# A layer with a gathered expert mixer: more row buffers in memory that lies idle

## The chip, the core and the metric

The kernel runs on one core of a Trainium2 chip. Its engines are TensorE (PE in the profile), VectorE (DVE), ScalarE (ACT), GpSimd (POOL) and SyncE (SP). Sixteen DMA engines carry data between HBM and the on-chip memory (SBUF). The metric is the device time of one execution in microseconds (us), the median of several.

## What is computed

One layer over 512 latent tokens of width 1024 with 256 context tokens. First comes a token mixer (a two-way state-space scan and a short convolution, with common projections in and out), then a mixer that fetches experts. This second part is what the change is about:

```python
def block(xb):                                        # 128 tokens
    q = (xb @ w_q).reshape(T, PEER_HEADS, 2, PEER_HALF)
    s = jnp.einsum('thpd,hpnd->thpn', q, keys)
    sv, si = lax.top_k(s, PEER_TOPK)                  # 16 of 128 keys, twice a head
    cand = sv[:, :, 0, :, None] + sv[:, :, 1, None, :]
    cv, ci = lax.top_k(cand.reshape(T, PEER_HEADS, -1), PEER_TOPK)
    eid = i1 * PEER_N_KEYS + i2                       # 16 experts of 16384 per head
    g = jax.nn.softmax(cv, axis=-1)
    u = jnp.take(u_tab, eid, axis=0)
    act = jax.nn.gelu(jnp.einsum('thkd,td->thk', u, xb))
    return jnp.einsum('thk,thkd->td', g * act, jnp.take(v_tab, eid, axis=0))
```

Every token thus fetches 8 x 16 = 128 experts, each a row u and a row v of 1024 float32 values. The layer's output is the residual stream plus the normed, scaled result.

## The kernel before

Everything lives in one array, `arena`, 196 KiB in each of 128 partitions, and `at(k, ...)` names a piece that begins at KiB k. Pieces are used again once their first contents are dead.

The 512 tokens are four tiles `t` of 128. The table `uv_tab` holds u and v of an expert side by side (8 KB). A **row** `n` of the program is one indirect DMA (L714, issued by POOL): each partition holds one token and fetches that token's k-th expert, so a row moves 128 x 8 KB = 1 MB. There are NPK = 512 rows, 128 for each tile, in a fixed order, and two rows make a **pair** j (256 pairs; 64 to a tile). Row n lands in slot n % 6 of the six 8-KiB buffers `gslot`.

What is done with a pair is written out by hand in lists that each engine follows in order (`rows_in_turn` builds them). DVE waits for the two rows and multiplies u with the token (L1886, twice), then does the pair's share of ranking work for rows to come, then adds the even row's v, weighted, to `vacc` (L1903; L1900 for a tile's first). ACT turns the products into weights (L1363, L1368) and makes a diagonal matrix of the odd row's weight (L1376). PE multiplies the odd row's v by it (L1081). A slot is free when its row's v is used: POOL waits for DVE's `row_added` (even rows) or PE's `row_multiplied` (odd rows) before it issues the row six later.

Ranking turns scores into expert numbers. Its unit is a group g: two heads of one tile, 32 rows, 16 pairs. 40 pieces of ranking are spread over the pairs before (`rank_at`), and group g is done by pair (g - 2) * 16 + 12, four pairs ahead of its first row.

From pair 25 to about pair 105 the second half of the token mixer (tiles 2 and 3) runs between the pairs as side work (`pe_side`, `act_side`, `dve_side`): projections, convolution, norms. Its weights come on SP's queue (L593) through a ring `wring` of four 8-KiB slots, then the query weights of tiles 2 and 3. SP stores finished tiles at the end of its list (L596).

Pieces that the change touches: `rows` (KiB 180 to 196: four vectors of the modulation, spread over all partitions by a DMA on ACT's queue, L1247), `qt` and `qTt` (152 to 160), `scur` (104 to 120: scores, eight units that tiles 2 and 3 use a second time), `h2s[0]` (128: the experts' input of tiles 0 and 1), `x1[0]` (32: their residual), `wring` (0 to 32).

Of the kernel before, what the change touches and what calls it, by code (L numbers as in the profile page):

```python
# [6 lines left out]

# [8 lines left out]
ACT = mybir.ActivationFunctionType  # L16
AX = mybir.AxisListType.X

P = 128
# [9 lines left out]
def build(nc, x, ctx_in, rows_a, rows_b, w_ada, w_in, w_dt, conv_w, dt_bias, a_log, d_skip, w_out, w_q, keys,  # L29
# [193 lines left out]
    act_side[p].append(("n1", NA + 1))  # L223
    both_pairs = set()
# [22 lines left out]

    def rows_in_turn(first, side):
        seq = list(first)
        for j in range(NBT):  # L250
            if j and j % BT == 0:
                seq.append(("vs", j // BT - 1))
            seq.append(("pk", j))
            seq += side[j]
            g = j // BP + 2
            if g < len(groups):
                if j % BP == 11:
                    seq.append(("rank", g))
                if j % BP == 12:
                    seq.append(("norm", g))  # L260
# [48 lines left out]
    with ExitStack() as stack:  # L309
# [62 lines left out]
        scur = at(104, NUA, 4, NKEYS)  # L372
        qt, qTt = at(152, 2, 512), at(156, 2, 4, P)
        gslot = [at(k, 2 * D) for k in (88, 96, 56, 64, 72, 80)]
        NGS = len(gslot)
        vbuf, vacc = at(160, D), at(164, D)
# [80 lines left out]
        s_fss, s_froot, s_fin, s_out = sem("out_squares"), sem("out_root"), sem("out_ready"), sem("out_stored")  # L457
# [56 lines left out]
        def landed(eng, n):  # L514
            eng.wait_ge(s_gsl[n % NGS], 16 * (n // NGS + 1))

        def row_u(n):
            return gslot[n % NGS][:, 0:D]

        def row_v(n):  # L520
            return gslot[n % NGS][:, D:2 * D]

# [48 lines left out]
        def _(sp):  # L571
# [22 lines left out]
            for t in range(LT):  # L594
                sp.wait_ge(s_fin, t + 1)
                sp.dma_start(out[0, t * P:(t + 1) * P, :], x1t[t]).then_inc(s_out, 16)  # L596
            sp.wait_ge(s_out, 16 * LT)
# [3 lines left out]
        def _(pool):  # L601
# [97 lines left out]
            for n in range(NPK):  # L699
                t, k = n // NE, n % NE  # L700
                if n % TOP == 0:
                    h = n // TOP
                    pool.wait_ge(s_eid, h + 1 if h < 2 else h // 2 + 2)
                if n in (2, 4):
                    pool.wait_ge(s_wou, n // 2)
                elif n in (3, 5):
                    await_filled(pool, ("wa", 1, 1, 1 if n == 3 else 0))
                if n >= NGS:
                    last = n - NGS
                    if by_pe(last):  # L710
                        pool.wait_ge(s_peused, pe_rows[last + 1])
                    else:
                        pool.wait_ge(s_vadd, dve_rows[last + 1])
                nc.gpsimd.indirect_dma_start(  # L714
                    gslot[n % NGS], None, uv_tab[0], bass.IndirectOffsetOnAxis(eid[t % 2][:, k:k + 1], 0)
                ).then_inc(s_gsl[n % NGS], 16)
# [390 lines left out]
        def _(act):  # L1107
# [200 lines left out]
            sc_early(1, 0)  # L1308
            def queries_T(m):

                for h in range(2):
                    ps = await_bank(act, ("h2T", m, h))
                    release(A(h2T[:, m % NA, 4 * h:4 * h + 4, :].rearrange("p k t -> p (k t)"), ps[:, :], ACT.Copy),
                            ("h2T", m, h))

            def query_half(m, q4, i):
                if i:
                    u = units.index((m, q4))
                    ps = await_bank(act, ("q", m, q4))
                    if u >= 2:  # L1320
                        await_filled(act, unit_name("qT", u - 2))
                    release(A(qt[:, u % 2], ps[:, :], ACT.Copy), ("q", m, q4))
# [8 lines left out]
            def scores(m, q4):  # L1331
                ps = await_bank(act, ("s", m, q4))
                u = units.index((m, q4))
                if u >= NUA:
                    act.wait_ge(s_cv, max(g for g in range(len(groups)) if groups[g][0:2] == units[u - NUA]) + 1)
                release(A(scur[:, u % NUA].rearrange("p i n -> p (i n)"), ps[:, :], ACT.Copy), ("s", m, q4))
# [11 lines left out]
            def first_scores(i):  # L1348
                ps = await_bank(act, ("s0", i))
                release(A(scur[:, 0, 2 * i:2 * i + 2].rearrange("p i n -> p (i n)"), ps[:, 0:WCOL], ACT.Copy), ("s0", i))  # L1350
# [65 lines left out]
            parts = {"h2T": queries_T, "q": query_half, "qT": query_T, "s": scores, "rank": gates,  # L1416
# [10 lines left out]
        def _(dve):  # L1427
# [340 lines left out]
            def modulated(m, n=None):  # L1768
                if m <= NA and n != 1:
                    dve.wait_ge(s_xr, m + 1)  # L1770
                    cols = slice(m, m + 1) if m < NA else slice(NA, LT)
# [46 lines left out]
            def rank(g):  # L1818
# [6 lines left out]
                yield from top16([scur[:, units.index((t, q4)) % NUA, first + l] for l in lists], [sv[:, l] for l in lists],  # L1825
# [169 lines left out]
```

## Time and profile before

| | us |
|---|---|
| median of 3 runs (1949.28 to 1954.58) | 1953.84 |
| the profiled execution | 1944.81 |
| its span, first to last instruction | 1943.1 |
| DVE busy in the span | 1472.9 (76%) |
| PE busy | 1464.8 (75%) |
| POOL busy | 899.3 (46%) |
| ACT busy | 509.1 (26%) |

The rows run from 510.8 us (first issue) to about 1931 us. The granted TensorE clock is 0.879 of full speed over the span. DMA share in the profile is the mean busy share of the 16 DMA engines. It goes a little above 1, since a packet is counted from its start to its end and the next one starts some nanoseconds earlier.

### The profile page before, as it was taken

Reading aid. Unit: us, or ns where it says so; the run is one execution under the profiler, and the core shown is the slowest. Engines: PE = TensorE matmul, PEld = TensorE weight load, DVE = VectorE, ACT = ScalarE, POOL = GpSimd, SP = SyncE. Lnnn points to the kernel's source line nnn. Section 1 sums busy time; section 2 is a strip of 40 time slices with the busy share of each in tenths; the row PEclk is TensorE's granted clock in tenths of the full one; section 3 lists DMA queues with packets and bytes.
Section 4 is the critical chain, followed back from the end, with each engine's and each line's share of the span. In section 5 each row is a group of like instructions: output and inputs, shape, how many; then the busy total and the mean of one; then the engine's idle time right before and its main releaser. Section 6 shows DMA issues by size and latency. Waiting matters only on the chain.

```text
span 1943.1 us, 15795 instructions
## 1 busy us (share of the span) xinstructions
PE 1464.8 (75%) x4607; PEld 850.0 (44%) x4607; DVE 1472.9 (76%) x2802; ACT 509.1 (26%) x1428; POOL 899.3 (46%) x658
## 2 busy tenths in 40 slices
PE   8999998889868888877777777768655555655564
PEld 4565586668735555554454333434311111211111
DVE  1655367784696878878977898878888898898876
ACT  3100220121243244213321532223222222222222
POOL 0778513330254444443444355435555555555553
PEclk9999999999978999998899898877888777677877
DMA  8443321125599999999999999999999999999997
GB/s 331 151 151 130 114 75 51 65 77 226 222 387 413 420 420 400 401 402 402 417 416 421 400 419 421 408 399 399 407 415 406 419 412 390 413 415 417 416 422 295
DMA packets 90795, 649.38 MB, mean 334 GB/s; under 512 B 10445, under 2 KB 10837, under 8 KB 12629
## 3 DMA queue, kind: packets, MB, share of 16 engines
q0 software_dynamic: 76448, 555.78, 70.2%
q1 hardware_dynamic: 13376, 90.25, 11.9%
q10 hardware_dynamic: 885, 2.34, 0.3%
q8 instruction: 38, 0.62, 0.1%
q14 instruction: 48, 0.39, 0.1%
HBM read 646.21 MB, written 2.11 MB: 334 GB/s over the span
## 4 chain that ended last, share of the span: by engine, by line
DMA 35%; PE 31%; DVE 19%; issue 7%; ACT 3%; POOL 3%; DVEq 0%; SPq 0%; POOLq 0%; ACTq 0%
DMA arena<-in_peer_uv,arena 35%; PE bank L782 10%; PE bank L1081 9%; DVE arena L1886 5%; DVE arena L1903 4%; POOL arena L714 3%; PE bank L971 3%; PE bank L819 2%; PE bank L737 2%; DVE arena L1662 1%; PE bank L1024 1%; ACT smalls L1376 1%; ACT arena L1368 1%; PE bank L1002 1%; PE bank L922 1%
## 5 line engine op out<-in xcount | busy, mean ns | idle before, releaser
L714 POOL DMA_INDIRECT arena<-in_peer_uv,arena x512 | 700.8, 1369 | 766.3 <-DVE arena L1903 471.3
L1081 PE MATMUL bank<-arena,smalls 128*128 128x512 f32 x1056 | 677.1, 777 | 426.7 <-ACT smalls L1376 426.6
L1886 DVE CUSTOM_DVE_ANT_0 arena<-arena 128x1024 f32<-128x1024 f32 x512 | 620.7, 1223 | 174.1 <-DMA arena<-in_peer_uv,arena 172.9
L1081 PEld LDWEIGHTS bank<-arena,smalls 128*128 128x128 f32 x1056 | 224.1, 231 | 800.1 <-ACT smalls L1376 602.0
L782 PE MATMUL bank<-arena 128*128 128x256 f32 (+1 forms) x1216 | 335.5, 433 | 4.6 <-ACT arena L1146 3.6
L1903 DVE SCALAR_TENSOR_TENSOR arena<-arena 128x1024 f32<-128x1024 f32 x244 | 311.9, 1278 | 34.7 <-ACT arena L1368 32.0
L1363 ACT ACTIVATE arena<-arena 128x2 f32<-128x2 f32 x256 | 52.1, 203 | 947.4 <-DVE arena L1886 947.3
L782 PEld LDWEIGHTS bank<-arena 128*128 128x128 f32 x1216 | 235.7, 195 | 108.3 <-issue 82.5
L1368 ACT ACTIVATE arena<-arena 128x1 f32<-128x1 f32 x512 | 123.0, 287 | 8.5
L1024 PE MATMUL bank<-arena 128*128 128x256 f32 x480 | 108.8, 380 | 0.0
L1376 ACT ACTIVATE smalls<-ident,arena 128x128 f32<-128x128 f32 x264 | 105.1, 401 | 8.4
L1024 PEld LDWEIGHTS bank<-arena 128*128 128x128 f32 x480 | 91.2, 191 | 22.9 <-issue 12.0
L679 POOL TENSOR_TENSOR arena<-early,smalls 128x512 f32<-128x512 f32 x32 | 40.6, 1289 | 103.3 <-PE bank L896 77.1
L631 POOL TENSOR_TENSOR arena<-arena,cs 128x2048 f32<-128x2048 f32 x16 | 57.7, 3608 | 33.6 <-PE bank L790 26.1
L1519 DVE TENSOR_SCALAR arena<-bank,early 128x512 f32<-128x512 f32 (+1 forms) x28 | 18.4, 692 | 70.7 <-PE bank L782 70.7
L1501 DVE SCALAR_TENSOR_TENSOR arena<-bank,early,arena 128x496 f32<-128x496 f32 (+1 forms) x112 | 62.6, 621 | 0.6
L1002 PE MATMUL bank<-arena 128*128 128x256 f32 x256 | 58.9, 384 | 0.0
L819 PE MATMUL bank<-arena 128*128 128x256 f32 x256 | 57.9, 383 | 0.0
L1002 PEld LDWEIGHTS bank<-arena 128*128 128x128 f32 x256 | 49.8, 195 | 15.1 <-issue 9.0
L971 PE MATMUL bank<-arena 128*128 128x256 f32 x256 | 56.0, 379 | 0.0
L819 PEld LDWEIGHTS bank<-arena 128*128 128x128 f32 x256 | 49.2, 193 | 10.1 <-issue 3.7
L971 PEld LDWEIGHTS bank<-arena 128*128 128x128 f32 x256 | 48.4, 190 | 6.5
(259 smaller groups left out, 1292.3 us busy)
## 6 DMA issues: line engine op xcount, KB each, us to landing
arena<-in_w_in SPq DMA_DIRECT2D x40, 1024.0 KB, 5.8
arena<-in_w_ada POOLq DMA_DIRECT2D x16, 1024.0 KB, 5.1
arena<-in_w_out SPq DMA_DIRECT2D x16, 1024.0 KB, 9.3
arena<-in_peer_w_q SPq DMA_DIRECT2D x16, 1024.0 KB, 9.2
arena<-in_w_ada SPq DMA_DIRECT2D x8, 1024.0 KB, 10.6
arena<-in_peer_uv,arena POOLq DMA_INDIRECT x512, 9.1
arena<-in_x SPq DMA_DIRECT2D x4, 512.0 KB, 12.1
arena<-row_scratch ACTq DMA_DIRECT2D x1, 2048.0 KB, 10.6
```

Source lines behind the costliest of these rows:

```text
L714: nc.gpsimd.indirect_dma_start(gslot[n % NGS], None, uv_tab[0], bass.IndirectOffsetOnAxis(eid[t % 2][:, k:k + 1], 0)).then_inc(s_gsl[n % N ...
L782: last = mm(dst, w[:, k, j * P:(j + 1) * P], hT(k), start=(k == 0), stop=(k == KD - 1))
L819: last = mm(ps[:, i * WCOL:(i + 1) * WCOL], hT_tile(halves[half][i], k), w[:, k, :], start=(k == 0), stop=(k == KD - 1))
L971: last = mm(ps[:, i * WCOL:(i + 1) * WCOL], src, w[:, k, :], start=(k == 0), stop=(k == KD - 1))
L1002: last = mm(ps[:, i * WCOL:(i + 1) * WCOL], src, w[:, k, :], start=(k == 0), stop=(k == KD - 1))
L1024: last = mm(ps[:, i * WCOL:(i + 1) * WCOL], h2T[:, m % NA, k, :], w[:, k, :], start=(k == 0), stop=(k == KD - 1))
L1081: last = mm(acc[h][:, :], diag[:, k % NDG], row_v(n)[:, h * 512:(h + 1) * 512], start=first, stop=last_one)
L1368: A(wexp[:, k + i:k + i + 1], gate[t % 2][:, k + i:k + i + 1], ACT.Copy, scale=gelu[:, k + i:k + i + 1]).then_inc(s_wexp, 1)
L1376: A(diag[:, r % NDG], ident[:], ACT.Copy, scale=wexp[:, k + i:k + i + 1]).then_inc(s_diag, 1)
L1501: return V.scalar_tensor_tensor(out=d, in0=s, scalar=w, in1=d, op0=ALU.mult, op1=ALU.add)
L1886: V.tensor_tensor_reduce(row_u(n), row_u(n), h2[t], 1.0, 0.0, ALU.mult, ALU.add, dots[:, k:k + 1]).then_inc(s_dot, 1)
L1903: V.scalar_tensor_tensor(out=vacc, in0=row_v(n), scalar=w, in1=vacc, op0=ALU.mult, op1=ALU.add).then_inc(s_vadd, 1)
```

## The change

Slots are no longer n % 6. A queue of slots is worked out ahead of time: a row takes the slot that has waited longest, and a slot of idle memory joins at a given row (and in two cases leaves again).

| slot | KiB | what lay there | joins at row | leaves at row | POOL waits once, at the joining row, for |
|---|---|---|---|---|---|
| S_ROWS | 188 | two vectors of `rows` | 24 | 170 | `h2` of tiles 0 and 1 made |
| S_QT | 152 | `qt`, `qTt` | 68 | 200 | scores of the last unit of tiles 0 and 1 |
| S_SCUR | 104 | scores of tile 0 | 100 | - | the ranking of tile 0 |
| S_ROWS | 188 | two vectors of `rows` | 216 | - | `h2` of tiles 2 and 3 made |
| S_H2 | 128 | `h2s[0]` | 276 | - | tiles 0 and 1 finished |
| S_X1 | 32 | `x1[0]` | 282 | - | tiles 0 and 1 stored |
| S_W0, S_W1 | 0, 8 | query weights | 302, 308 | - | PE's use of these weights |

So there are 7 slots from row 24, 8 from 68, 9 from 100, 8 from 170, 7 from 200, 8 from 216, 9 from 276, 10 from 282, 11 from 302 and 12 from 308 on.

Three things follow in the code. Vectors in S_ROWS are fetched a second time for tiles 2 and 3 (`late_modulation`, 1 MB, on ACT's queue at pair 90). Ranking ends earlier by half the slots: group g is done at pair (g - 1) * 16 - slots // 2 - 1, so up to three pairs earlier than before. The scores of tile 2 get a piece of their own (KiB 136), and those of tile 3 take the place of tile 1's.

```diff
+    slot_comes = {24: S_ROWS, 68: S_QT, 100: S_SCUR, 216: S_ROWS, 276: S_H2, 282: S_X1, 302: S_W0, 308: S_W1}
+    slot_goes = {170: S_ROWS, 200: S_QT}
+    order, last_row, uses = deque(range(SLOTS)), {}, {}
+    for n in range(NPK):
+        if n in slot_comes:
+            order.appendleft(slot_comes[n])
+        if n in slot_goes:
+            order.remove(slot_goes[n])
...
+        slot = order.popleft()
+        order.append(slot)
...
+    rank_end_at = {g: (g - 1) * BP - slots_at[(g - 1) * 2 * BP] // 2 - 1 for g in range(2, len(groups))}
...
-        end = (g - 2) * BP + 12
-        begin = max(0, end - BP, ready.get(groups[g][0:2], 0))
+        end = rank_end_at[g]
+        begin = max(rank_end_at.get(g - 1, 0), end - BP, ready.get(groups[g][0:2], 0))
...
-        gslot = [at(k, 2 * D) for k in (88, 96, 56, 64, 72, 80)]
+        gslot = [at(k, 2 * D) for k in (88, 96, 56, 64, 72, 80, 188, 152, 104, 128, 32, 0, 8)]
...
-                if n >= NGS:
-                    last = n - NGS
...
+                if n in slot_comes:
+                    if slot == S_ROWS:
+                        pool.wait_ge(s_h2, NA if n // NE < 1 else LT)
...
+                    elif slot == S_H2:
+                        pool.wait_ge(s_fin, NA)
+                    elif slot == S_X1:
+                        pool.wait_ge(s_out[0], 16 * NA)
...
+                if prior_row[n] is not None:
+                    row_done(pool, prior_row[n])
...
+            def late_modulation():
+
+                row_done(act, last_before[S_ROWS])
+                act.dma_start(late_rows, row_scratch[2 * KD:4 * KD].rearrange("(a r) p -> a (r p)", a=1)
+                              .partition_broadcast(P)[:, 0]).then_inc(s_rowb, 16)
```

On POOL, rows 271 to 276 before: each waits for the use of the row six earlier, and row 272 also for its group's expert numbers.

```order
L714 DMA arena<-in_peer_uv,arena 128x2048 [waits row_multiplied]
L714 DMA arena<-in_peer_uv,arena 128x2048 [waits row_added,expert_ids_ready]
L714 DMA arena<-in_peer_uv,arena 128x2048 [waits row_multiplied]
L714 DMA arena<-in_peer_uv,arena 128x2048 [waits row_added]
L714 DMA arena<-in_peer_uv,arena 128x2048 [waits row_multiplied]
L714 DMA arena<-in_peer_uv,arena 128x2048 [waits row_added]
```

The same six rows in the changed kernel, where a slot joins at row 276 (`out_ready` is DVE's word that a tile is finished):

```order
L758 DMA arena<-in_peer_uv,arena 128x2048 [waits row_multiplied]
L758 DMA arena<-in_peer_uv,arena 128x2048 [waits row_added,expert_ids_ready]
L758 DMA arena<-in_peer_uv,arena 128x2048 [waits row_multiplied]
L758 DMA arena<-in_peer_uv,arena 128x2048 [waits row_added]
L758 DMA arena<-in_peer_uv,arena 128x2048 [waits row_multiplied]
L758 DMA arena<-in_peer_uv,arena 128x2048 [waits out_ready]
```

The order of the rows is the same; row 276 waits for the former owner of its memory and for no earlier row, and row 282 likewise for the landing of the stores of tiles 0 and 1 (`out0_stored`).

On ACT before, pair 91, the side work behind it (L1259) and the beginning of group 7's exponential (L1357):

```order
L1363 ACTIVATE arena<-arena 128x2 [waits dot_done]
L1368 ACTIVATE arena<-arena 128x1 [waits gates_ready,gelu_ready]
L1368 ACTIVATE arena<-arena 128x1
L1376 ACTIVATE smalls<-ident,arena 128x128 [waits row_multiplied,weights_ready]
L1259 ACTIVATE arena<-bank,scss 128x256 [waits bank2_free,bank3_full]
L1259 ACTIVATE arena<-bank,scss 128x256
L1357 ACT_TABLE_LOAD
```

On ACT in the changed kernel, pair 90 and what follows it, up to the same exponential (L1409 there):

```order
L1415 ACTIVATE arena<-arena 128x2 [waits dot_done]
L1420 ACTIVATE arena<-arena 128x1 [waits gates_ready,gelu_ready]
L1420 ACTIVATE arena<-arena 128x1
L1428 ACTIVATE smalls<-ident,arena 128x128 [waits row_multiplied,weights_ready]
L1356 DMA arena<-row_scratch 128x2048 [waits row_multiplied]
L1409 ACT_TABLE_LOAD
L1409 ACTIVATE smalls<-smalls 128x32 [waits candidates_ranked]
```

The second fetch of the vectors (L1356) is new and stands behind pair 90's weights, and the exponential has moved from behind pair 91 to behind pair 90.

## Rows read from the trace of the kernel before

**Rows 1.** The page: DMA by slice (tenths, GB/s), chain of waits, costliest groups.

```profile
DMA  8443321125599999999999999999999999999997
GB/s 331 151 151 130 114 75 51 65 77 226 222 387 413 420 420 400 401 402 402 417 416 421 400 419 421 408 399 399 407 415 406 419 412 390 413 415 417 416 422 295
...
DMA 35%; PE 31%; DVE 19%; issue 7%; ACT 3%; POOL 3%; DVEq 0%; SPq 0%; POOLq 0%; ACTq 0%
...
L714 POOL DMA_INDIRECT arena<-in_peer_uv,arena x512 | 700.8, 1369 | 766.3 <-DVE arena L1903 471.3
```

**Rows 2.** Busy time by stretch; last two columns are DMA share and GB/s.

```profile
core 0: us, PE busy (x) PEld busy (x) DVE busy (x) ACT busy (x) POOL busy (x), PEclk, DMA share, GB/s
520.00:590.00 70.00, 55.07 (x175) 33.42 (x174) 62.93 (x134) 27.64 (x70) 38.51 (x25) 0.85 0.98 391
590.00:750.00 160.00, 130.42 (x476) 88.04 (x475) 120.20 (x241) 54.35 (x145) 71.24 (x53) 0.93 1.01 421
750.00:1000.00 250.00, 198.88 (x647) 127.80 (x646) 212.53 (x431) 75.05 (x225) 101.70 (x83) 0.91 0.99 405
1000.00:1240.00 240.00, 175.69 (x510) 97.53 (x508) 193.33 (x384) 73.17 (x218) 114.96 (x87) 0.92 1.01 416
1240.00:1440.00 200.00, 141.70 (x375) 76.27 (x376) 170.12 (x333) 61.05 (x178) 101.24 (x73) 0.81 1.00 402
1440.00:1900.00 460.00, 262.99 (x362) 82.03 (x360) 396.39 (x752) 115.68 (x380) 257.95 (x182) 0.76 1.00 413
```

**Rows 3.** Waits of POOL's queue from 590 us on: total us, times, longest.

```profile
POOL arena L714 <- DVE arena L1903: 453.0, 220, 6.9
POOL arena L714 <- PE bank L1081: 158.0, 136, 5.1
```

**Rows 4.** Two late spells of DVE in windows of 10 us, columns as in Rows 2.

```profile
750.00:760.00 10.00, 10.00 (x39) 7.24 (x37) 8.04 (x20) 3.09 (x15) 3.85 (x4) 0.93 1.00 412
760.00:770.00 10.00, 7.45 (x26) 4.48 (x24) 9.97 (x20) 5.68 (x13) 6.01 (x4) 1.00 0.84 329
...
1610.00:1620.00 10.00, 5.88 (x8) 2.06 (x8) 9.89 (x21) 2.17 (x8) 3.67 (x2) 0.66 0.87 340
1620.00:1630.00 10.00, 3.97 (x8) 1.35 (x8) 8.68 (x21) 5.03 (x11) 7.15 (x5) 1.00 0.93 362
1630.00:1640.00 10.00, 4.05 (x5) 1.67 (x6) 9.90 (x17) 2.17 (x8) 4.47 (x3) 0.77 1.01 405
1640.00:1650.00 10.00, 5.67 (x9) 1.85 (x8) 9.18 (x20) 2.17 (x8) 5.57 (x4) 0.84 1.01 422
```

**Rows 5.** POOL's and DVE's instructions in that second spell (start, us).

```profile
1608.49 0.95 POOL L714 DMA_INDIRECT arena<-in_peer_uv,arena  x1 [2.18 <-PEq L1090]
1614.09 1.69 POOL L714 DMA_INDIRECT arena<-in_peer_uv,arena  x1 [4.66 <-DVE arena L1900]
1617.97 1.99 POOL L714 DMA_INDIRECT arena<-in_peer_uv,arena  x1 [2.19 <-PE bank L1081]
...
1608.83 1.23 DVE L1914 TENSOR_TENSOR arena<-arena 128x1024 f32<-128x1024 f32 x1 [3.75 <-ACTq L1385]
```

**Rows 6.** Issue to landing of L714's rows: 590 to 750, 1000 to 1240, 1440 to 1900.

```profile
DMA to landing us min/median/max: 8.1/11.5/17.4
...
DMA to landing us min/median/max: 6.5/9.2/15.8
...
DMA to landing us min/median/max: 6.2/9.0/10.6
```

**Rows 7.** DMA issues on the page: KB each, us to landing.

```profile
arena<-in_w_in SPq DMA_DIRECT2D x40, 1024.0 KB, 5.8
...
arena<-row_scratch ACTq DMA_DIRECT2D x1, 2048.0 KB, 10.6
```

**Rows 8.** Late steady state: DVE's wait for a row, within one pair.

```profile
1898.86 1.23 DVE L1886 CUSTOM_DVE_ANT_0 arena<-arena 128x1024 f32<-128x1024 f32 x1 [0.71 <-DMA arena<-in_peer_uv,arena]
```

**Rows 9.** The store of tile 1 (issue, then landing) and DVE's first product of row 272.

```profile
1305.50 0.34 SPq L596 DMA_DIRECT2D out<-arena  x1
...
DMA to landing us min/median/max: 8.8/8.8/8.8
...
1318.77 1.21 DVE L1886 CUSTOM_DVE_ANT_0 arena<-arena 128x1024 f32<-128x1024 f32 x1
```

More of the change, by code:

```diff
@@ L8 @@
+from collections import deque
 from contextlib import ExitStack
@@ L223, in build @@
     act_side[p].append(("n1", NA + 1))
+    act_side[90].append(("rows",))
     both_pairs = set()
@@ L246, in build @@
         dve_rows.append(dve_rows[-1] + (not by_pe(n)))
+    SLOTS = 6
+    S_ROWS, S_QT, S_SCUR, S_H2, S_X1, S_W0, S_W1 = range(SLOTS, SLOTS + 7)
+    slot_comes = {24: S_ROWS, 68: S_QT, 100: S_SCUR, 216: S_ROWS, 276: S_H2, 282: S_X1, 302: S_W0, 308: S_W1}
+    slot_goes = {170: S_ROWS, 200: S_QT}
+    slot_of, slot_uses, prior_row, slots_at, last_before = [], [], [], [], {}
+    order, last_row, uses = deque(range(SLOTS)), {}, {}
[4 more added lines that the diff above has]
+            order.remove(slot_goes[n])
+            last_before[slot_goes[n]] = last_row[slot_goes[n]]
+        slot = order.popleft()
+        order.append(slot)
+        uses[slot] = uses.get(slot, 0) + 1
+        slot_of.append(slot)
+        slot_uses.append(uses[slot])
+        prior_row.append(last_row.get(slot))
+        slots_at.append(len(order))
+        last_row[slot] = n
+    rank_end_at = {g: (g - 1) * BP - slots_at[(g - 1) * 2 * BP] // 2 - 1 for g in range(2, len(groups))}
+    rank_done = {end - 1: g for g, end in rank_end_at.items()}
+    norm_due = {end: g for g, end in rank_end_at.items()}
     def rows_in_turn(first, side):
@@ L456, in build @@
         s_vcp = sem("products_copied")
-        s_fss, s_froot, s_fin, s_out = sem("out_squares"), sem("out_root"), sem("out_ready"), sem("out_stored")
+        s_fss, s_froot, s_fin = sem("out_squares"), sem("out_root"), sem("out_ready")
+        s_out = [sem(f"out{n}_stored") for n in range(2)]
         s_zy, s_sqB, s_sqaB = sem("late_z_multiplied"), sem("late_sc_squared"), sem("late_sc_squares_added")
@@ L595, in _ @@
                 sp.wait_ge(s_fin, t + 1)
-                sp.dma_start(out[0, t * P:(t + 1) * P, :], x1t[t]).then_inc(s_out, 16)
-            sp.wait_ge(s_out, 16 * LT)
+                sp.dma_start(out[0, t * P:(t + 1) * P, :], x1t[t]).then_inc(s_out[t // NA], 16)
+            for n in range(2):
+                sp.wait_ge(s_out[n], 16 * NA)
         @block.gpsimd
@@ L1333, in scores @@
                 u = units.index((m, q4))
-                if u >= NUA:
-                    act.wait_ge(s_cv, max(g for g in range(len(groups)) if groups[g][0:2] == units[u - NUA]) + 1)
-                release(A(scur[:, u % NUA].rearrange("p i n -> p (i n)"), ps[:, :], ACT.Copy), ("s", m, q4))
+                if m == LT - 1:
+                    act.wait_ge(s_cv, groups.index((1, q4, (0, 1))) + 1)
+                release(A(scur[m][q4].rearrange("p i n -> p (i n)"), ps[:, :], ACT.Copy), ("s", m, q4))
                 await_read(act, ("s", m, q4))
@@ L1414, in late_wo @@
                     sc_drain(nq, 1)
-            parts = {"h2T": queries_T, "q": query_half, "qT": query_T, "s": scores, "rank": gates,
+            parts = {"rows": late_modulation, "h2T": queries_T, "q": query_half, "qT": query_T, "s": scores, "rank": gates,
                      "pk": pick, "vs": products, "fin": finish, "z": late_z, "gs": group_squares,
@@ L1824, in rank @@
                 first = 2 * hs[0]
-                yield from top16([scur[:, units.index((t, q4)) % NUA, first + l] for l in lists], [sv[:, l] for l in lists],
+                yield from top16([scur[t][q4][:, first + l] for l in lists], [sv[:, l] for l in lists],
                                  [si[:, l] for l in lists])
```

43 lines of the change are left out of this document (27 added, 16 removed).

## The prediction

> **What bounds the kernel now.** I read the page's slices first: from the eleventh of 40 slices on, the DMA row stands at 9 and moves 387 to 422 GB/s, while no engine is as busy as that. The chain of waits names the rows' DMA as its largest piece (35%), and POOL, which issues the rows, sat idle 766 us, most of it until DVE had used an older row's v [rows 1]. So the second part of the kernel is a stream of 1 MB rows through the DMA engines, held back at times by the lack of a free slot.
>
> How far the stream is from its limit is read from the stretches. From 590 to 750 us it runs at share 1.01 and 421 GB/s. I take 421 as the full rate: 1.0486 MB at 421 GB/s is 2.49 us a row. The other stretches fall short of it [rows 2]. Time lost is length x (1 - rate / 421):
>
> - 520 to 590: 70 x (1 - 391/421) = 5.0 us
> - 750 to 1000: 250 x (1 - 405/421) = 9.5 us
> - 1000 to 1240: 240 x (1 - 416/421) = 2.9 us
> - 1240 to 1440: 200 x (1 - 402/421) = 9.0 us
> - 1440 to 1900: 460 x (1 - 413/421) = 8.7 us
>
> That is 35 us, and it is all that more slots can ever give back. The first line is out of reach, because the first new slot joins at row 24, near its end: 30.1 us remain.
>
> Why the stream falls short: POOL waits for a slot before nearly every row, 220 times for DVE and 136 times for PE [rows 3]. With DVE on time this costs nothing, since a few rows are under way. But DVE has side work in lumps. From 760 to 770 it is busy 9.97 of 10 us and the DMA share falls to 0.84; from 1610 to 1630, at a tile's end, to 0.87 and 0.93 [rows 4]. There DVE waits 3.75 us for ACT's copies, then works off what is late, and POOL's issues stand 5.6 and 3.9 us apart instead of 2.5 [rows 5]. This is a cushion that is too thin, not an engine that is too slow: over the stretches DVE is busy 81 to 86% [rows 2].
>
> **The change part by part.**
>
> *Idle engines (gain).* Split the 30.1 us by the share column, full being 1.01 [rows 2]: 250 x 0.02 / 1.01 = 5.0 us from 750 on, 200 x 0.01 / 1.01 = 2.0 from 1240, 460 x 0.01 / 1.01 = 4.6 from 1440, none from 1000 to 1240: 11.6 us in which engines were really idle. The spells shown lose 10 x (1.01 - 0.84) / 1.01 = 1.7 us and (0.14 + 0.08) x 10 / 1.01 = 2.2 us [rows 4]. One more slot is one more row queued, 2.49 us of DMA work, which is more than either; at 760 us (near row 83) the new kernel has 8 slots, at 1610 us 12. DVE then has to catch up: at 85% busy it gains 0.15 us for each us, so 2.5 us take 17 us. I let 10 of the 11.6 us come back.
>
> *Packets that take longer (part gain).* The other 30.1 - 11.6 = 18.5 us are lost at a full share, so packets took longer. From 1630 to 1640, right behind a starved spell, the share is 1.01 and the rate 405; ten microseconds later 422 [rows 4]. And the stretch at full rate has a median of 11.5 us from issue to landing, that is some four rows queued or under way, against 9.0 us in the last stretch at 413 GB/s [rows 2, 6]. Both say that a short queue goes with longer packets, and the new slots lengthen it by 2.5 to 15 us. Against it: two rows side by side are no proof of cause. I take a third, 6 us; the bounds are 0 and 18.5.
>
> A page's measurement fits here: the Trainium skill, "DMA: Bandwidth & Descriptors", section Bandwidth, has 341 GB/s for a single transfer of 1 MB and 425 for 16 MB, so the rate rises with the bytes under way. By that alone the 413 of the last stretch would come to 425 and more would return than I take; no stretch here is above 421 [rows 2].
>
> *The second fetch (loss).* `late_modulation` moves 1 MB more at pair 90, in a stretch with share 1.01 [rows 2], so nothing hides it. At least it costs 2.5 us (a row's time). The first fetch, 2 MB by the same pattern, took 10.6 us from issue to landing [rows 7]; half of that, 5.3, is the other end. I take 3, nearer the low end, as landing holds latency that the stream hides. On ACT the issue is one instruction, and DVE asks for the result nine pairs later, some 45 us.
>
> *Waits that are added.* ACT waits at pair 90 for row 161 (pair 80) and at the first query of tiles 2 and 3 for row 196: both long used. The joins at rows 24, 68, 100, 216, 302 and 308 wait for work that ends, by the lists, several pairs before POOL comes to them; the ones at 276 and 282 are below as a rival. Before, row 276 would wait for a row behind `out_ready` on DVE's list anyway. Nothing for all of these.
>
> *Ranking earlier by up to three pairs.* The same instructions on the same engine, at most four pieces a pair; the expert numbers stay about a pair ahead of the issue that asks for them, as before, because the issue comes earlier by as much. Nothing.
>
> *DVE as the next limit.* In the late steady state it still waits 0.71 us for a row in each pair of two rows, 4.98 us [rows 8]; 30 us over 1300 are 2.3%, which a DVE at 86% has room for.
>
> *Sum.* -10 - 6 + 3 = -13 us. Own time of the profiled execution: 1944.8 - 13 = 1931.8 us, a ratio of 0.9933. That execution is 0.5% faster than the median of the runs, 1953.8; the ratio is carried over: 1941 us. With the terms at their ends (idle part 6 to 11.6, long packets 0 to 18.5, fetch 5.3 to 2.5) this case alone reaches from 1953 to 1926.
>
> **The rivals.**
>
> *All of it comes back.* If long packets are a matter of the short queue alone, the stream runs at 421 from 750 us on: -30.1 + 3 = -27 us, ratio 0.986, 1927 us. For it: 160 us at full rate with the longer queue [rows 2, 6]. Against it: the rate of the stretch from 1000 to 1240 is 416 with a median landing of 9.2 us, hardly longer than the 9.0 us of the last [rows 2, 6], so something else matters too.
>
> *Nothing comes back.* If a few of the 16 engines are slow by nature, a row is there only when the slowest has delivered; a longer queue only lets the others run ahead, and in the end they wait as long as before. Then the change costs the fetch alone: +3 us (2.5 to 5.3), 1957 us, within 0.3%. Against it: at full rate the mean share is 1.01, so all engines are busy [rows 2]; and in the spells DVE and POOL are visibly late [rows 4, 5]. For it: 18.5 us lie in packets, not in idle engines.
> The Trainium skill, "DMA: Bandwidth & Descriptors", section Latency and other measured facts, says that DMA engines 7 and 15 are usually slower than the rest when GpSimd issues. By that rule this rival would hold; the profile does not tell the engines apart, but its share of 1.01 speaks against a lasting difference.
>
> *A join stalls POOL: slower.* POOL is in order, so at row 282 it stops every later row until tile 1 is stored. Before, the store was issued at 1305.5 and landed 8.8 us later, at 1314.3, while row 272, whose use frees a slot for row 281, was first touched at 1318.8 [rows 9]. So there are 4.5 us of room, and behind them nine rows in flight, 22 us. The stall begins to cost once the store takes more than 8.8 + 4.5 + 22 = 35 us; at 50 us it would be 15 us lost, with nothing gained by then: 1944.8 - 8 + 3 + 15 = 1954.8, ratio 1.005, 1964 us. For it: SP issues the store behind all its loads, and it shares the DMA engines with a longer queue of rows. Against it: the weights, which share them too, land in 5.8 us in the median of all [rows 7].
>
> **How the numbers follow.** Forecast 0.54; all comes back 0.18; nothing 0.20; slower by a stall 0.08. About 0.3% (5.9 us) is what a measurement of this kernel can tell from no change. Faster by more than that: all of the second, and 0.48 of the 0.54 (its slow end is at no change): 0.66. Within: 0.06 and the third: 0.26. Slower: 0.08. The range is 1926 to 1957: from the full return to the bare cost of the fetch; the stall and a little of the fast side are left out. The likeliest case alone holds 1926 to 1953.
>
> **What would show it.** DMA rate 415 to 421 GB/s in all stretches from 750 us on and no window of 10 us below 390 show the idle part right; a rate of 420 throughout shows the first rival, a rate as before the second. Issue to landing should grow from 9.0 to about 11 us with 7 slots, 16 with 9 and 24 with 12; DVE's busy share from 1440 to 1900 should rise by one or two hundredths. The second fetch is one DMA on ACT's queue, with one row some 3 us late beside it. A hole in POOL's issues at row 282 longer than 20 us would show the stall. The forecast is wrong if the share is 1.01 and the rate still 405.

## The result, and the profile after

The changed kernel takes 1929.91 us (median of four runs, 1927.09 to 1931.61), the kernel before, run beside it, 1951.56 (1944.35 to 1954.58). The ratio is 0.9889, 95% interval 0.987 to 0.9908: 21.7 us faster. The forecast was 13 us less: the right direction, inside the range of 1926 to 1957, but little more than half of what came. The first rival, that all of the lost time comes back (1927 us, ratio 0.986), lies closer to the result than the forecast (1941 us, 0.9933).

The two profiled executions lie closer together than the medians: 1931.61 against 1944.81 us, 13.2 us. Both numbers come up again below.

Line numbers shift: rows are issued at L758 (L714 before), DVE's product is L1940 (L1886), its v-add L1957 (L1903), PE's row L1125 (L1081).

The page of the changed kernel: DMA by slice, chain of waits, and POOL's group (answers to [rows 1]).

```profile
DMA  8433311116499999999999999999999999999994
GB/s 336 150 139 144 110 66 66 66 66 240 167 389 415 421 421 421 421 421 421 422 421 420 405 412 421 421 421 416 421 421 422 421 421 423 421 421 421 422 421 206
...
L758 POOL DMA_INDIRECT arena<-in_peer_uv,arena x512 | 696.6, 1361 | 738.5 <-DVE arena L1957 445.1
```

Before, nineteen slices of the row part lay between 387 and 416 GB/s; now, ahead of the last slice, all but five are at 420 to 423. The stretches say the same (answers to [rows 2], columns as there).

```profile
520.00:590.00 70.00, 53.59 (x175) 32.92 (x174) 62.37 (x143) 24.29 (x63) 39.13 (x27) 0.88 0.99 393
590.00:750.00 160.00, 129.83 (x486) 87.97 (x484) 122.50 (x244) 55.89 (x145) 73.37 (x54) 0.96 1.01 421
750.00:1000.00 250.00, 202.16 (x669) 129.86 (x670) 219.26 (x445) 77.54 (x237) 106.31 (x86) 0.92 1.01 421
1000.00:1240.00 240.00, 174.28 (x492) 95.83 (x491) 193.55 (x379) 75.24 (x221) 114.06 (x85) 0.89 1.01 416
1240.00:1440.00 200.00, 135.90 (x383) 73.37 (x381) 174.46 (x356) 60.10 (x180) 110.53 (x81) 0.86 1.01 420
1440.00:1890.00 450.00, 260.92 (x355) 81.63 (x356) 387.89 (x725) 114.59 (x376) 250.30 (x178) 0.73 1.01 421
```

From 750 us on 405, 402 and 413 have become 421, 420 and 421. Only 1000 to 1240 stands where it was, at 416. It holds two 10 us windows at 369 GB/s, the lowest behind 750 us, and there POOL waits for PE (first two rows: windows; then POOL's issues, start, us, wait in brackets).

```profile
1100.00:1110.00 10.00, 9.34 (x22) 3.91 (x21) 7.79 (x16) 5.32 (x14) 7.83 (x6) 1.00 0.98 369
1120.00:1130.00 10.00, 8.91 (x19) 3.49 (x19) 9.02 (x18) 2.76 (x10) 5.40 (x5) 0.90 0.98 369
...
1097.26 1.12 POOL L758 DMA_INDIRECT arena<-in_peer_uv,arena  x1 [5.66 <-PE bank L1125]
...
1121.01 1.33 POOL L758 DMA_INDIRECT arena<-in_peer_uv,arena  x1 [5.00 <-PE bank L1125]
```

The rows now stand in a long queue. Issue to landing of L758's rows, 1440 to 1890 us, where it was 9.0 us [rows 6]; then the second fetch, 1 MB (answer to [rows 7]); and POOL's longest wait around row 282 (answer to [rows 9]).

```profile
DMA to landing us min/median/max: 21.5/23.8/25.4
...
arena<-row_scratch ACTq DMA_DIRECT2D x1, 1024.0 KB, 8.9
...
1305.89 1.69 POOL L758 DMA_INDIRECT arena<-in_peer_uv,arena  x1 [4.05 <-DVE arena L1957]
```

**The new thing is at the end.** Stretches of 5 us, the first of before, the others of the changed kernel (last columns: DMA share, GB/s).

```profile
1925.00:1930.00 5.00, 1.99 (x5) 0.68 (x4) 3.66 (x5) 1.14 (x5) 0.00 (x0) 0.94 0.46 192
```

```profile
1895.00:1900.00 5.00, 3.81 (x6) 1.17 (x4) 3.68 (x6) 1.08 (x4) 0.00 (x0) 0.50 1.02 424
1900.00:1905.00 5.00, 2.73 (x6) 0.68 (x4) 3.72 (x6) 1.08 (x4) 0.00 (x0) 0.97 0.66 275
1905.00:1910.00 5.00, 2.83 (x4) 1.17 (x4) 3.73 (x6) 1.08 (x4) 0.00 (x0) 0.71 0.08 33
1910.00:1915.00 5.00, 2.81 (x6) 0.68 (x4) 3.74 (x6) 1.08 (x4) 0.00 (x0) 0.94 0.05 21
```

Before, all DMA engines stop together at about 1927.3 us (5 x 0.46 us into the window). After, the share falls to 0.08 and 0.05 for ten microseconds: that is, for most of it, one engine of sixteen (1/16 = 0.06) still at work, while most of the others stopped at about 1903.2 (from 0.66: (0.66 - 0.06) / 0.95 x 5 = 3.2 us into the window). The trace also keeps every DMA packet with its start, duration and size: by these the second to last engine stops at 1906.3 and the last at 1914.1. The last row is whole only when that one has delivered its part; DVE's product of it starts at 1914.55, having waited for the DMA. So most engines are 24 us earlier than before, and the last one takes 11 of them back: 13, as the two profiled executions show.

Where does it fall behind? DVE's waits for a row tell it. Products that wait, late in the changed kernel (start, us; wait in brackets).

```profile
1445.51 1.22 DVE L1940 CUSTOM_DVE_ANT_0 arena<-arena 128x1024 f32<-128x1024 f32 x1 [1.66 <-DMA arena<-in_peer_uv,arena]
...
1516.04 1.23 DVE L1940 CUSTOM_DVE_ANT_0 arena<-arena 128x1024 f32<-128x1024 f32 x1 [1.67 <-DMA arena<-in_peer_uv,arena]
...
1576.66 1.23 DVE L1940 CUSTOM_DVE_ANT_0 arena<-arena 128x1024 f32<-128x1024 f32 x1 [1.70 <-DMA arena<-in_peer_uv,arena]
...
1708.93 1.23 DVE L1940 CUSTOM_DVE_ANT_0 arena<-arena 128x1024 f32<-128x1024 f32 x1 [1.55 <-DMA arena<-in_peer_uv,arena]
...
1859.04 1.23 DVE L1940 CUSTOM_DVE_ANT_0 arena<-arena 128x1024 f32<-128x1024 f32 x1 [0.72 <-DMA arena<-in_peer_uv,arena]
...
1864.98 1.22 DVE L1940 CUSTOM_DVE_ANT_0 arena<-arena 128x1024 f32<-128x1024 f32 x1 [1.69 <-DMA arena<-in_peer_uv,arena]
...
1869.95 1.23 DVE L1940 CUSTOM_DVE_ANT_0 arena<-arena 128x1024 f32<-128x1024 f32 x1 [0.71 <-DMA arena<-in_peer_uv,arena]
```

An ordinary pair waits 0.7 us and takes 4.97 us (1864.98 to 1869.95). Now and then one takes 5.94 (1859.04 to 1864.98): some row comes 1.0 us late, although rows stand some ten deep in the queue. These late rows are 60 to 70 us apart (70.5, 60.6), with wider gaps where ranking between the products leaves no wait to be seen. The next pair does not make the microsecond good: it again waits 0.7 us and takes 4.97. That fits one DMA engine that loses 1 us at a time, at a regular pace, while with a long queue the others run ahead of it.

What has that pace? The page's DMA queues include two of kind "instruction". From 1440 to 1890 us DVE has 725 busy instructions and about one bare wait a pair, some 90: that is 120 in 66 us.

### The profile page after: what moved, and what is told of

Same layout as the page of the kernel before. It is cut to its first block, busy times and chain, and to the rows that moved or that the text cites. A ratio compares the mean times of both kernels' runs of the same rounds, so it can differ in the third digit from the quotient of the medians.

```text
span 1929.9 us, 15795 instructions
## 1 busy us (share of the span) xinstructions
PE 1455.7 (75%) x4607; PEld 845.4 (44%) x4607; DVE 1472.0 (76%) x2802; ACT 508.7 (26%) x1428; POOL 895.0 (46%) x658
## 4 chain that ended last, share of the span: by engine, by line
DMA 40%; PE 26%; DVE 24%; issue 6%; ACT 3%; POOL 2%; SPq 0%; DVEq 0%; POOLq 0%; ACTq 0%
DMA arena<-in_peer_uv,arena 39%; PE bank L826 11%; DVE arena L1940 8%; DVE arena L1957 5%; PE bank L1125 4%; PE bank L1015 3%; POOL arena L758 2%; PE bank L863 1%; PE bank L781 1%; DVE arena L1714 1%; PE bank L1046 1%; ACT arena L1420 1%; DVE arena L1904 1%; PE bank L966 1%; DVE arena L1553 1%
## 5 line engine op out<-in xcount | busy, mean ns | idle before, releaser
L758 POOL DMA_INDIRECT arena<-in_peer_uv,arena x512 | 696.6, 1361 | 738.5 <-DVE arena L1957 445.1
L1125 PE MATMUL bank<-arena,smalls 128*128 128x512 f32 x1056 | 668.2, 768 | 422.4 <-ACT smalls L1428 421.8
L1940 DVE CUSTOM_DVE_ANT_0 arena<-arena 128x1024 f32<-128x1024 f32 x512 | 619.0, 1222 | 160.4 <-DMA arena<-in_peer_uv,arena 158.9
L1125 PEld LDWEIGHTS bank<-arena,smalls 128*128 128x128 f32 x1056 | 221.7, 228 | 792.1 <-ACT smalls L1428 596.9
L1957 DVE SCALAR_TENSOR_TENSOR arena<-arena 128x1024 f32<-128x1024 f32 x244 | 311.7, 1277 | 35.5 <-ACT arena L1420 32.8
L1046 PE MATMUL bank<-arena 128*128 128x256 f32 x256 | 60.6, 392 | 0.4 <-DVE arena L1773 0.4
```

The lines of the kernel that those rows point to most:

```text
L758: nc.gpsimd.indirect_dma_start(gslot[slot], None, uv_tab[0], bass.IndirectOffsetOnAxis(eid[t % 2][:, k:k + 1], 0)).then_inc(s_gsl[slot], 16)
L1046: last = mm(ps[:, i * WCOL:(i + 1) * WCOL], src, w[:, k, :], start=(k == 0), stop=(k == KD - 1))
L1125: last = mm(acc[h][:, :], diag[:, k % NDG], row_v(n)[:, h * 512:(h + 1) * 512], start=first, stop=last_one)
L1940: V.tensor_tensor_reduce(row_u(n), row_u(n), h2[t], 1.0, 0.0, ALU.mult, ALU.add, dots[:, k:k + 1]).then_inc(s_dot, 1)
L1957: V.scalar_tensor_tensor(out=vacc, in0=row_v(n), scalar=w, in1=vacc, op0=ALU.mult, op1=ALU.add).then_inc(s_vadd, 1)
```

## The theories

- **Depth.** Six slots are just too few for a slot's round trip; a seventh brings most of the gain.
- **Share** (the prediction's). What was idle comes back; what lay in longer packets comes back only in part.
- **Code.** The engine that is late in the end is the one that carries DVE's instructions. It loses about 1 us for each fetch of 120 to 130. Its rival: that engine is slow by nature, or through POOL's issues.

## How many slots, and which

**One slot more, nothing else.** Edit of the changed kernel (second fetch and its waits out as well):

```
-    slot_comes = {24: S_ROWS, 68: S_QT, 100: S_SCUR, 216: S_ROWS, 276: S_H2, ...
-    slot_goes = {170: S_ROWS, 200: S_QT}
+    slot_comes = {100: S_SCUR}
+    slot_goes = {}
```

> One slot more than before, from row 100 to the end, and nothing else (no second fetch, no further joins). Depth theory: the six slots are just too few to bridge DVE's late spells, and one more 2.49 us row bridges most of them, so the rate from 750 us on goes from about 410 to 418 or more and the time falls by 14 to 20 us (ratio about 0.991). Share theory (the prediction's: idle engines come back, long packets only in part): -6 to -10 us (0.996). If the gain goes by the number of slots (six at most gave 22 us): -4 us (0.998).

Measured: 1935.24 us, ratio 0.9914 (0.9894 to 0.9935). Its stretches from 750 us on:

```profile
750.00:1000.00 250.00, 197.75 (x652) 127.55 (x653) 217.67 (x438) 77.70 (x237) 105.83 (x84) 0.92 1.01 415
1000.00:1240.00 240.00, 179.46 (x505) 100.00 (x504) 192.67 (x384) 73.14 (x218) 114.81 (x87) 0.88 1.01 417
1240.00:1440.00 200.00, 140.00 (x380) 73.97 (x380) 176.22 (x351) 63.24 (x186) 108.36 (x76) 0.84 1.01 417
1440.00:1900.00 460.00, 269.32 (x364) 83.89 (x364) 396.93 (x746) 115.94 (x382) 261.84 (x183) 0.73 1.01 416
```

One slot brings three quarters of the gain (0.0086 of 0.0111), as the depth theory has it. The share theory's 0.996 lies outside the interval. The rate, 415 to 417, stays short of the 418 that I had expected.

**One slot less.** Edit of the kernel before:

```
-        gslot = [at(k, 2 * D) for k in (88, 96, 56, 64, 72, 80)]
+        gslot = [at(k, 2 * D) for k in (88, 96, 56, 64, 72)]
```

> The kernel before with five row slots in place of six, nothing else. Depth theory: the cost of a missing slot rises steeply where the queue is too short for DVE's late spells, so the loss is larger than the whole gain of the change: +25 to +50 us (ratio 1.013 to 1.026), DMA rate in the last stretch about 400, share below 1.00. If the gain goes evenly by the number of slots (22 us for six at most): +4 us (1.002).

Measured: 2113.07 us, ratio 1.0808 (1.0768 to 1.0849): 162 us slower, three times and more what I expected. Its last stretch:

```profile
1440.00:1900.00 460.00, 255.87 (x381) 90.09 (x380) 344.07 (x675) 100.71 (x327) 205.92 (x152) 0.70 0.94 349
```

This gives the rule that I had missed. At 349 GB/s a row takes 1.0486 / 0.349 = 3.00 us, so one of five slots comes round in 15.0 us. With six slots at 413 GB/s [rows 2] it is 6 x 2.54 = 15.2 us: the same. That is how long a slot needs on average, in the last stretch, from one issue to the next (landing, product, weight, v-add or PE's row, POOL's issue). Six slots at the full rate would have to come round in 6 x 2.49 = 14.9 us. So the kernel before had no reserve there; a seventh slot allows 17.4. The figure is no constant: from 590 to 750 us six slots did carry 421 GB/s [rows 2].

**Early joins alone, late joins alone.** The first keeps the joins up to row 216 and ends with 8 slots; the second has six slots up to row 276 and then 7 to 10, with no second fetch.

```
-    slot_comes = {24: S_ROWS, ..., 216: S_ROWS, 276: S_H2, 282: S_X1, 302: S_W0, 308: S_W1}
+    slot_comes = {24: S_ROWS, 68: S_QT, 100: S_SCUR, 216: S_ROWS}                # early
+    slot_comes = {276: S_H2, 282: S_X1, 302: S_W0, 308: S_W1}                   # late
```

> The changed kernel without its four joins from row 276 on: 8 slots from row 216 to the end, second fetch kept. Depth theory: 8 slots bridge every spell, so the last stretch still runs at 420 to 421 and the time is that of the changed kernel within 3 us (ratio 0.989 to 0.991 against before). If the late joins carry the gain: the last stretch falls back to 413 and the time is about 9 us longer than the changed kernel's (0.994). If one late DMA engine sets the end, the joins from 9 slots up are worth nothing, and the tail with one engine at work at the end is shorter here (about 5 us for 10) at the same time.

> Six slots up to row 276, then the four late joins only (7 to 10 slots), no second fetch. Depth theory: the stretches before 1310 us stay as in the kernel before (405, 416, and 402 up to there), the last one goes from 413 to 421: about -12 us (0.994) of the 22. If one late DMA engine takes back what a long queue gives (the last row of the changed kernel lands over a spread of 12 us): the spread at the end is as large here, and less than 8 us remain (0.996).

Measured: early 1933.19 us, 0.9914 (0.9897 to 0.993); late 1941.71 us, 0.9959 (0.9942 to 0.9976). Last stretch of the early one, then the late one from 750 us on.

```profile
1440.00:1890.00 450.00, 257.28 (x357) 79.90 (x356) 388.63 (x730) 114.67 (x376) 249.18 (x178) 0.75 1.01 417
```

```profile
750.00:1000.00 250.00, 195.30 (x628) 124.79 (x628) 209.10 (x420) 75.56 (x229) 96.49 (x80) 0.90 0.98 396
1000.00:1240.00 240.00, 184.18 (x508) 104.35 (x509) 188.40 (x378) 72.40 (x216) 109.30 (x84) 0.84 0.99 402
1240.00:1440.00 200.00, 137.29 (x386) 74.98 (x384) 172.28 (x339) 61.01 (x176) 106.15 (x77) 0.84 1.01 414
1440.00:1900.00 460.00, 266.49 (x364) 83.64 (x364) 399.76 (x763) 117.81 (x388) 260.93 (x183) 0.76 1.01 422
```

The early kernel's rate stays at 417 in the last stretch (I had expected 420), yet it lies within some 3 us of the changed kernel. Its end shows why:

```profile
1905.00:1910.00 5.00, 3.58 (x5) 1.21 (x6) 3.75 (x6) 1.08 (x4) 0.00 (x0) 0.72 0.15 61
1910.00:1915.00 5.00, 2.07 (x5) 0.81 (x4) 3.75 (x6) 1.09 (x4) 0.00 (x0) 0.96 0.02 8
```

The last engine ends some 6 us behind the others here and 11 in the changed kernel: four slots more let the others run further ahead, and the last one ends no sooner. Between 417 and 421 GB/s next to nothing is gained, because the rate is a mean over engines and a row waits for the last one. The late kernel has 422 in its last stretch and keeps a gain of 8 us, not 12. Its last engine ends about 8 us behind the others, less than the changed kernel's 11, so the expectation of an equal spread failed. How the 4 us were lost in its median run is not shown, since the profiled execution (1954.77 us) is the slowest of its ten runs, 13 us above their median.

Its first two rows show something else. Up to row 276 this kernel has six slots as before, and in this execution it runs at 396 and 402 GB/s where the profiled execution of before had 405 and 416 [rows 2]. By the prediction's formula that is 13 us more lost in these two stretches, as much as this execution lies above its median. So with six slots one execution can lose more than another; the profiled one of before was among its best.

**The second fetch alone**, with six slots throughout and the other edits kept:

> Six slots throughout as before, with the second fetch of 1 MB at pair 90 and the changed kernel's other edits (score buffers, two store semaphores). The prediction's term: +3 us, between +2.5 and +5.3 (ratio 1.0015). If the fetch falls into DMA time that stands idle anyway with six slots: 0. If the other edits cost or gain something, it shows as a difference beyond that.

Measured: 1950.75 us, ratio 1.0012 (0.9993 to 1.0031). That agrees with +3 us and doesn't rule out nothing. The other edits cost or gain nothing that can be seen, so the gain is not theirs.

## Whose engine is late

**The changed kernel again**, twice, for comparison on the same chip as what follows:

> The changed kernel again, beside the two that follow: ratio 0.989 within 0.002, and again a tail of about 10 us at a DMA share near 0.06 (one engine of 16) ahead of the last row's landing.

> The changed kernel once more, beside the three that follow, which differ from it by a few us: ratio 0.989.

Measured: 1931.10 us, 0.9892 (0.9866 to 0.9917), and 1932.13 us, 0.991 (0.9892 to 0.9929).

**More code on DVE, more code on PE.** Bare semaphore increments that nobody waits for:

```
             def pick(j):                              # DVE
...
+                if j >= 110:
+                    for _ in range(4):
+                        V.sem_inc(s_pad, 1)
```
```
             def add_rows(j):                          # PE
+                if j >= 110:
+                    for _ in range(8):
+                        nc.tensor.sem_inc(s_pad, 1)
```

> The changed kernel with 4 bare semaphore increments more on DVE in each pair from pair 110 on, 584 instructions. Code theory: the DMA engine that is late in the end is the one that carries DVE's instructions, and loses about 1.0 us for every 128 of them; 4.6 fetches more make the tail at the end longer by 4 to 5 us and the time by as much (1934.5 where the changed kernel takes 1930). If that engine is slow by nature, or by the row issues: tail and time as in the changed kernel within 1.5 us, since DVE has 0.6 us to spare in a pair and the additions take about 0.25.

> The changed kernel with 8 bare semaphore increments more on PE in each pair from pair 110 on, 1168 instructions. Code theory: PE's instructions are carried by another DMA engine, which is about 3 us late in the end and may become 5 to 8 us late, still less than the last one: no change of the time (within 1.5 us). If any further instruction fetch slows the same late engine: +5 us as for DVE or more.

Measured: DVE 1937.29 us (1935.33 to 1939.60), 0.9922 (0.9895 to 0.9948); PE 1931.56 us (1930.78 to 1934.45), 0.99 (0.9873 to 0.9927). Beside 1931.10 for the changed kernel (1930.05 to 1935.29) that is +6.2 and +0.5 us, and none of the DVE kernel's runs is as fast as the slowest of the other, though by 0.04 us only, and the intervals of the two ratios overlap. The packets below carry more weight than these four runs each.

The instruction queues on the page (packets, MB, share): the changed kernel, then DVE's, then PE's.

```profile
q8 instruction: 37, 0.61, 0.1%
q14 instruction: 48, 0.39, 0.1%
```

```profile
q14 instruction: 53, 0.43, 0.1%
```

```profile
q8 instruction: 42, 0.69, 0.1%
q14 instruction: 48, 0.39, 0.1%
```

584 instructions on DVE are five packets more of about 8 KB (0.39 MB / 48), 1168 on PE five more of about 16 KB. The ends, in windows of 5 us: DVE's kernel with its last stretch, then PE's.

```profile
1440.00:1890.00 450.00, 263.61 (x355) 82.61 (x356) 387.67 (x729) 114.61 (x376) 251.03 (x178) 0.73 1.01 421
...
1900.00:1905.00 5.00, 2.00 (x4) 0.66 (x3) 3.68 (x6) 1.09 (x4) 0.00 (x0) 0.88 0.88 365
1905.00:1910.00 5.00, 3.67 (x7) 1.02 (x5) 3.73 (x6) 1.09 (x4) 0.00 (x0) 0.78 0.09 39
1910.00:1915.00 5.00, 2.06 (x5) 0.86 (x4) 3.74 (x6) 1.08 (x4) 0.00 (x0) 0.90 0.06 26
1915.00:1920.00 5.00, 3.28 (x4) 0.86 (x4) 3.72 (x6) 1.08 (x4) 0.00 (x0) 0.50 0.07 28
```

```profile
1905.00:1910.00 5.00, 2.05 (x5) 0.68 (x4) 3.66 (x5) 1.09 (x4) 0.00 (x0) 0.94 0.15 62
1910.00:1915.00 5.00, 2.56 (x4) 1.00 (x4) 3.66 (x5) 1.08 (x4) 0.00 (x0) 0.50 0.06 26
```

With more code on DVE the others stop at much the same time as in the changed kernel (about 1904 us), and the last engine ends some 17 us behind them in place of 11. DVE's busy time in the last stretch is as before (387.67 against 387.89) and the rate is 421, so it is not DVE that is slower. With twice as many instructions on PE a second engine is somewhat later (0.15 in the first of the two windows), and the last one ends as it did.

The kept packets settle it. In the DVE kernel only one engine is at work behind 1907.4 us, and the last of its fetches falls into that time. Here is its queue from 1919.0 to 1921.3 us, in 40 slices; a packet counts in full in the slice in which it starts, so 3 stands for about 0.3 us and 9 for 0.8 or more.

```profile
DMA  0300003000030000030000900000000000000000
q0 software_dynamic: 5, 0.03, 5.2%
q14 instruction: 1, 0.01, 0.9%
```

The fetch (0.32 us, the last 3) stands in the one late engine's own row of packets, and the packet of a row right behind it takes 0.97 us, where the median is 0.31. So one fetch costs that engine 0.98 us: 0.33 for itself and 0.65 by which the next packet is longer. In the changed kernel seven such fetches start from 1440 us on, at 1443.7, 1514.0, 1574.9, 1646.6, 1706.8, 1774.3 and 1862.9 us, each with a packet of 0.97 us behind it; the first three, the fifth and the last stand 1.8 to 2.1 us ahead of the late products at 1445.51, 1516.04, 1576.66, 1708.93 and 1864.98.

The landings of a row's sixteen parts, kept for two of the slots in full, show how the lag grows. At 1318 us the last part lands 2.9 us behind the median part, at 1902 us 10.6. It grows by 0.7 to 1.0 us at each of the nine fetches between and by no more than 0.1 us otherwise; the other fifteen parts stay within 3 us of the median. In the DVE kernel the lag goes from 5.6 to 16.8 us over twelve fetches. An engine that is slow by nature, or through POOL's issues, would fall behind between the fetches too. That settles it for the code theory: from 1318 us on, the last engine's growing lag is made of fetches of DVE's code.

The Trainium skill, "Runtime: NRT & Kernel Launch", section Instruction fetch mechanics, says that each engine's sequencer refills its instruction memory through a DMA queue of its own, in blocks of 16 KiB, and that the cost is mostly hidden. PE's packets of 16 KB agree. The rest does not: the page of the profile has two instruction queues for five engines, q14's packets are of 8 KB, and in a kernel that keeps all DMA engines full the cost isn't hidden. Besides DVE's, q14 carries fetches of a second kind that don't change with DVE's code (nine from 1240 us on, the next packet 0.65 to 0.69 us); whose they are is not shown.

Which of the sixteen DMA engines it is the profile doesn't say, and why the packet behind a fetch takes longer was not tried.

**Less code on DVE, and no second fetch.** The first edit lets ACT take over DVE's wait for its own last addition; the second leaves out the slot that needs the fetch; the third does both.

```
-                    dve.wait_ge(s_vadd, dve_rows[n])
...
+                if not by_pe(n) and dve_rows[n] != dve_rows[t * NE]:       # ACT, ahead of the weights
+                    act.wait_ge(s_vadd, dve_rows[n])
```
```
-    slot_comes = {24: S_ROWS, 68: S_QT, 100: S_SCUR, 216: S_ROWS, 276: S_H2, ...
+    slot_comes = {68: S_QT, 100: S_SCUR, 276: S_H2, 282: S_X1, 302: S_W0, 308: S_W1}
```

> The changed kernel with 252 instructions less in DVE's code: DVE's wait for its own last addition ahead of each v-add is taken over by ACT (it stands ahead of the weights, where the addition has long ended). Code theory: 252 of DVE's instructions are 2.0 fetches, so the engine that is last in the end is 2 us less behind and the time 2 us shorter (ratio 0.988); ACT's 252 more instructions fall to another engine. If the tail is not a matter of DVE's code: no change, as DVE spends 0.02 us on such a wait.

> The changed kernel without the slot that needs the second fetch (6 slots to row 68, 7 to 100, 8 to 200, 7 to 276, then 8 to 11), so 1 MB less to move. Since 7 slots from row 100 came within 4 us of the changed kernel, the slot is worth little, and 2.5 to 3 us of DMA time fall away: 2 us faster than the changed kernel (ratio 0.988). If the early slot at rows 24 to 68 or the second from 216 to 276 carries part of the gain: 2 us slower (0.990).

> The two edits before it together: 4 us faster than the changed kernel if both do what the code theory and the fetch's price say (ratio 0.987), and faster than either.

Measured: less code 1928.27 us, 0.9887 (0.9865 to 0.9909); no fetch 1930.06 us, 0.9897 (0.9875 to 0.9919); both 1928.20 us, 0.9887 (0.9866 to 0.9909); the changed kernel beside them 1932.13. q14 of the first:

```profile
q14 instruction: 46, 0.38, 0.0%
```

Its end, in windows of 5 us:

```profile
1900.00:1905.00 5.00, 3.55 (x5) 1.25 (x6) 3.76 (x6) 1.09 (x4) 0.00 (x0) 0.72 0.25 103
1905.00:1910.00 5.00, 2.06 (x5) 0.78 (x4) 3.73 (x6) 1.08 (x4) 0.00 (x0) 0.96 0.06 26
1910.00:1915.00 5.00, 3.74 (x5) 1.08 (x5) 3.74 (x6) 1.09 (x4) 0.00 (x0) 0.70 0.02 8
```

Two packets less, as expected (DVE has 244 instructions fewer in the trace, ACT as many as before), and all four runs (1927.99 to 1928.97) below all six of the changed kernel beside them (1929.66 to 1935.54). But the intervals of the ratios overlap, and the changed kernel's earlier runs came down to 1927.09. Nor is the lag at the end smaller: the last row's last part lands 10.7 us behind the median part, as in the changed kernel (10.6), because that engine is already 5.0 us behind at 1314 us (2.9 there). From there the lag grows by 5.7 us over seven fetches, against 7.7 over nine. So I take the direction as likely; its size, and whether it came by the shorter code, stay open. Both together gave no more than the first alone, against the expectation. None of the three beats the changed kernel by a difference that these runs prove; at least the slot of rows 24 to 170 and from 216 on, with its fetch, is not needed.

## Why the prediction was right in direction and wrong in size

**The step that failed** is the size of the term "longer packets": -6 us was put in, a third of 18.5, and 15 or more came back. The sum hid it, because it had no term for the lag of one DMA engine, +11 us. The step from the sum to the forecast failed as well: the ratio of one fast execution was carried over to the median.

**What bounds the kernel: right, but not sharp enough.** A stream of rows, held back for lack of slots: the kernels with seven and with five slots show it. I saw the cushion as too thin for DVE's spells. The five-slot kernel shows more: in the last stretch the mean round trip of a slot, 15 us, was all that six slots could carry. The numbers for that stood in the rows I had (six slots, 2.49 us a row).

**Idle engines, -10 us of 11.6: came back.** The share is 1.01 in every stretch from 590 us on.

**Longer packets, -6 us of 18.5: the term that was mis-sized.** From 750 us on only 1000 to 1240 is still short: 2.9 us, and 0.5 from 1240 on. So 26.7 of the 30.1 us of DMA time came back, about 15 us of them out of this term, if the idle part came back whole. The kept packets say the same: of the rows' packets between 1440 and 1880 us, 313 took over 0.43 us before and 17 after, and each of the 17 stands right behind an instruction fetch. Two signs spoke for a full return, and the guess of a third went against both. The split itself was of little use: seven slots took away both parts at once. Of the first rival I said that "something else matters too" from 1000 to 1240. That was right; POOL's waits for PE there are a likely part of it, which no run tests (three profiled executions of the changed kernel have 416, 413 and 417 there).

**Second fetch, +3 us:** agrees with the experiment (+0.12%, -0.07 to +0.31), landing 8.9 us. It came out at 1066.7 us, with no stall beside it.

**What the sum left out: one engine's lag, +11 us.** The rival "nothing comes back" held the right mechanism: a longer queue only lets the others run ahead of the slowest. I gave it all or nothing; it holds for the part beyond 417 GB/s. Only the cause was another: the engine is not slow by nature. My argument against it, a share of 1.01, was weak: an engine that loses 1 us in 66 is as busy as the rest. The Trainium skill, "DMA: Bandwidth & Descriptors", section Latency and other measured facts, puts two usually slower engines down, as a best guess, to GpSimd's issues; the one here answers to DVE's code.

**The sum for the profiled executions was right by luck:** -13 forecast, -13.2 measured, and two errors that cancel: 24 us earlier for most engines and 11 us later for one.

**The median: the ratio was carried over from the best execution.** I noted that the profiled execution of before was 0.5% faster than the median and assumed the same ratio for the others. What makes other executions with six slots slower can be the same loss (396 and 402 GB/s in the late kernel's profiled one), and the new slots would remove that too. One execution shows it; another, the fetch kernel's (1950.55 us, six slots throughout), loses no more from 750 us on than the profiled one of before, so this is a likely account and not a shown one. Of the 21.7 us, 13.2 lie between the profiled executions, 6.8 are the distance of before's profiled one from its median (1951.56 - 1944.81), 1.7 that of the changed one's. The spread of runs shrinks with it: 1944 to 1955 before, 1927 to 1932 after (over all runs on record 1942 to 1959 and 1927 to 1936). Why executions with six slots differ among themselves stays open.

**Further signs.** Landing of 24 us with twelve slots: right (23.8). No hole at row 282: right, 4.05 us at most. No window below 390: wrong, two at 369. DVE's share from 1440 on: no rise (387.89 / 450 = 0.862 as before), which is the late engine again, since DVE waits for its part of each row.

## What to carry to other kernels

Compare buffers x transfer time with the round trip of a buffer. Here the two were equal with six slots: one slot less cost 8%, and one more brought three quarters of all there was to gain. When the mean DMA rate stands at its ceiling, look at the end of the stream: a share of 1/16 for some microseconds shows one engine behind, and rows are only as early as that one. Beware of a single profiled execution that is faster than the median: here the change was worth 13.2 us between profiled executions and 21.7 us between medians.

## What the runs showed of the hardware

- Fetching DVE's code takes DMA time from one engine, 0.98 us for each fetch of 8 KB (0.33 us, and the packet behind it takes 0.97 in place of 0.31). Five more of them (584 instructions) made that engine end some 17 us behind the others in place of 11 and the kernel 6.2 us slower. Twice as many instructions on PE, five packets of 16 KB, cost 0.5 us, within the noise.
- In the last stretch the rows' stream ran at 349 GB/s with 5 slots, 413 with 6, 416 with 7, 417 with 8 and 421 to 422 with 10 to 12.
